# Where a side strand of projection panels runs among top-k selection and attention maps

**Profile.** How to read it: one execution, slowest core, us unless ns; L and a number is a source line. 1 busy time by engine, 2 the same in 40 slices (tenths; PEclk the granted TensorE clock), 3 DMA queues, 4 the chain that set the end, 5 groups by cost and what they waited for, 6 DMA issues and landing times.

```text
span 2476.7 us, 31957 instructions
## 1 busy us (share of the span) xinstructions
PE 2401.1 (97%) x12049; PEld 1936.8 (78%) x12056; DVE 1424.7 (58%) x2366; ACT 1019.7 (41%) x1732; POOL 273.8 (11%) x260
## 2 busy tenths in 40 slices
PE   8999899999999999999999999889999999999998
PEld 7877788888887788788888867767888777678886
DVE  3545565655655666566556459847533578666333
ACT  3656564332334444443233334444422344445223
POOL 0000011000001000000000136301100133111001
PEclk8999899999999999999999999999999999999999
DMA  4311002442433111124334312200222221102321
GB/s 181 108 51 43 1 10 85 153 145 105 151 129 101 60 52 60 52 102 153 128 122 151 119 60 69 69 29 32 94 95 101 77 74 63 43 27 77 102 94 51
DMA packets 58039, 211.77 MB, mean 86 GB/s; under 512 B 6432, under 2 KB 6560, under 8 KB 57888
## 3 DMA queue, kind: packets, MB, share of 16 engines
q1 hardware_dynamic: 57456, 208.86, 24.5%
q10 hardware_dynamic: 432, 0.85, 0.1%
HBM read 207.60 MB, written 2.10 MB: 85 GB/s over the span
## 4 chain that ended last, share of the span: by engine, by line
PE 84%; DVE 6%; issue 4%; ACT 4%; POOL 1%; DMA 0%; SPq 0%; ACTq 0%; DVEq 0%; POOLq 0%
PE bank L458 77%; PE last_bank L458 5%; PE bank L468 3%; DVE arena L1141 1%; DVE arena L2226 1%; DVE arena L2228 1%; ACT wparts L566 1%; DVE small L827 1%; ACT arena L815 1%; POOL rstd L625 0%; DMA cb_sb<-cb_dram 0%; DVE wparts L570 0%; ACT arena L2134 0%; DVE arena_r L584 0%; DVE arena L1002 0%
## 5 line engine op out<-in xcount | busy, mean ns | idle before, releaser
L458 PE MATMUL bank<-hT,wparts 128*128 128x512 f32 x5568 | 1348.3, 398 | 5.7 <-DMA cb_sb<-cb_dram 3.5
L458 PEld LDWEIGHTS bank<-hT,wparts 128*128 128x128 f32 x5568 | 1043.5, 190 | 240.0 <-issue 23.8
L570 DVE TENSOR_TENSOR wparts<-ring,wparts 128x1024 fp32r<-128x1024 f32 x290 | 366.8, 1265 | 427.1 <-ACT wparts L566 426.9
L458 PE MATMUL bank<-arena_r,wparts 128*128 128x512 f32 x2400 | 566.1, 396 | 0.0
L458 PEld LDWEIGHTS bank<-arena_r,wparts 128*128 128x128 f32 x2400 | 450.0, 188 | 108.5 <-DVE arena_r L600 0.3
L566 ACT ACTIVATE wparts<-ring 128x1024 fp32r<-128x1024 f32 x332 | 348.3, 1050 | 164.6 <-PE bank L458 132.4
L815 ACT ACTIVATE arena<-bank,small 128x128 f32<-128x128 f32 (+3 forms) x192 | 100.9, 526 | 143.0 <-DVE small L827 141.6
L468 PE MATMUL bank<-cf_sb,arena 128*128 128x128 f32 (+1 forms) x816 | 133.7, 282 | 18.0 <-DMA cf_sb<-cf_dram 4.9
L458 PE MATMUL last_bank<-arena 128*128 128x64 f32 x992 | 139.9, 279 | 9.0 <-DVE arena L850 4.5
L458 PEld LDWEIGHTS last_bank<-arena 128*128 128x128 f32 x992 | 131.4, 201 | 17.1 <-issue 9.5
L827 DVE TENSOR_REDUCE small<-bank 128x1 f32<-128x128 f32 (+3 forms) x192 | 93.5, 487 | 58.3 <-PE bank L458 46.5
(11 more groups left out here) (273 smaller groups left out, 2106.2 us busy)
## 6 DMA issues: line engine op xcount, KB each, us to landing
ring<-weights_dram SPq DMA_DIRECT2D x388, 512.0 KB, 3.4
arena<-x_dram SPq DMA_DIRECT2D x4, 512.0 KB, 5.9
out_dram<-arena SPq DMA_DIRECT2D x4, 512.0 KB, 4.0
rot<-rot_dram SPq DMA_DIRECT2D x1, 512.0 KB, 10.8
rot<-rot_dram ACTq DMA_DIRECT2D x1, 512.0 KB, 3.1
cf_sb<-cf_dram SPq DMA_DIRECT2D x1, 416.0 KB, 9.0
cb_sb<-cb_dram SPq DMA_DIRECT2D x1, 264.0 KB, 10.0
vecs<-vec_dram ACTq DMA_DIRECT2D x1, 258.5 KB, 5.8
```

What stands on the lines that cost most here:

```text
L458: i = pe.matmul(*args, **kw)
L570: eng.tensor_tensor(wparts[:, slot, 1, :, :], ring[:, p % RAW, :, :], wparts[:, slot, 0, :, :].bitcast(F32), ALU.subtract)\
```

**Old kernel.**

| | before |
|---|---|
| median of 3 runs | 2475.3 us (2474.42 to 2478.86) |
| the profiled execution's own time | 2478.57 us |
| its span | 2476.7 us |
| TensorE matmul busy | 2401.1 us, 97% |
| VectorE busy | 1424.7 us, 58% |
| ScalarE busy | 1019.7 us, 41% |
| GpSimd busy | 273.8 us, 11% |
| mean granted TensorE clock | 0.983 |

**Task.**

```python
h = _rmsnorm(x, norm_g) * (1.0 + scale[:, None, :]) + shift[:, None, :]
proj = h @ w_in
(q, k, v, g_att, qi, ki, wi, z, xbc, dt_raw, gl_att, gl_ssd) = _split_cols(proj, IN_SIZES)
...
# sparse attention, by blocks of 128 queries
dots = jnp.einsum('bqhd,bsd->bqhs', qib, ki32) * IDX_DIM ** -0.5
score = jnp.einsum('bqhs,bqh->bqs', jax.nn.relu(dots), wb)
score = jnp.where(admissible[None], score, NEG)
_, sel = lax.top_k(score, topk)            # topk = 128 of 512 keys
...
p = jax.nn.softmax(logits, axis=-1)        # over the chosen keys, 8 heads
o = jnp.einsum('bqhk,bqkd->bqhd', p, vg)
...
y_att = (o_att * jax.nn.silu(g_att)) @ w_branch_a
xbc = jax.nn.silu(_causal_dwconv(xbc, conv_w, conv_b))   # 4 taps, 12 chunks of 128
```

**Modification.**

`spread(a, b, c)` gives a list that mixes a steps of strand 0, b of strand 1 and c of strand 2 evenly. The change alters the counts of strand 0: 19 to 16 in part two, 14 to 11 in part three, 7 to 13 among the last 19 map steps. The order within each strand is the same.

```diff
             rounds, ahead = TOPK // 8, 4
             first = 3 * len(later) + 2 + 3 * EARLY - 4
             order = [1, 0] * 4 + spread(first, 8 + rounds + ahead)
-            order += spread(3 * 5 + 4, rounds - ahead, 8) + spread(3 * 4 + 2, rounds, 8) + spread(3 * 2 + 1, 0, 19)
+            order += spread(3 * 4 + 4, rounds - ahead, 8) + spread(3 * 3 + 2, rounds, 8) + spread(3 * 4 + 1, 0, 19)
             then(alternate(order, *strands))
```

**Predicted.** Part two and the nearly full map steps were taken as TensorE-bound, part three as VectorE-bound. Per layer -5 + 2.2 + 8, about 5 us at worst, 3.5 to 4 with later holes; twice that, 7 to 8: 2482 us, range 2475 to 2489.

**After the run.** The kernel now needs 0.67% more time.

The changed kernel takes 2491.43 us (median of 4 runs, 2489.65 to 2493.42) against 2475.36 us before: ratio 1.0067, 95% interval 1.0054 to 1.008, so 13 to 20 us slower.

The account below looks back on a forecast made before the run.

Parts of the forecast that it names:

- the main step: Both layers of the second block: two gate panels leave part three, where TensorE idles, for nearly full map steps, 8 us longer.
- Part two, the selection of the third query tile, is bounded by TensorE: TensorE busy 24.00 of 24 us, VectorE 20.04; losing one convolution panel shortens this part by about 5 us per layer.
- Part three, the selection of the last query tile, gains 2.2 us: VectorE, busy 32.10 of 33 us, takes on one convolution panel's three taps at 0.75 us: 2.2 us longer per layer.
- Part three loses nothing by giving up two gate panels: Last query tile's top-k: the TensorE work leaving did not bound it; VectorE did, with TensorE idle 3.1 us.
- The last nineteen map steps: They take in 11.6 us of TensorE work with 4.3 us of holes, perhaps 1 us staying: 8 us longer per layer.
- Gate panels would fill holes behind the maps as well: Later holes take gate panels too, so the loss per layer is 3.5 to 4 us, not about 5.
- The idle TensorE of part three might lose clock: TensorE's idle time in part three grows, and its clock, already 0.95 there, may dip further; no time given.
- A rival that ended at 2473 us: Panels fill the maps' exponential waits; parts two and three shrink by 4.9 us; two layers end 2 us earlier; no chance stated.

**Why the prediction was wrong.**

The prediction was slower by 7 us, 2482 us, at most 2489; it came out 16 us slower, at 2491.43 us. The direction was right, and so was the main step, that gate panels cost more beside the maps than beside the selection. The sum was less than half of what it had to be.

Main cause of the outcome: in each layer the change moves two gate panels from a stretch whose length VectorE's selection sets (the top-k of the last query tile) to one whose length TensorE's busy time sets (the last softmax maps, the map steps). With these two panels moved alone the kernel took 2493.86 us, ratio 1.0071, as much as the loss of the whole change: the selection stretch stayed at 35.7 us (35.4 before) with TensorE idle 10.3 us in place of 3.1, and the map steps went from 48.5 to 58.6 us. With the selection shortened to 128 keys in both kernels, the change cost 2 to 4 us in place of 16. With two thirds of the moved gates' matmuls left out, the kernel before did not change (ratio 1.0004), while the changed kernel came down from a ratio of 1.0067 to 1.0041.

Point by point, per layer:

- Part two, the selection of the third query tile, is bounded by TensorE and shortens by about 5 us with one convolution panel gone: this step failed, and it is the largest miss. Part two shortened by 2.0 and 2.8 us, and 1.1 us of that was a single VectorE instruction that no longer ran beside GpSimd. TensorE's work there fell by 4.0 and 4.8 us, but VectorE still had 35.5 us of work in 41.0 us, with all of its 18 taps (its multiply-adds for the convolution). The prediction had looked at a window of 24 us in which TensorE was full, out of 43; over the whole part VectorE was busy 36.7 us before, close behind TensorE's 39.2, and the two wait for each other in turn (TensorE 3.8 us for taps, VectorE 5.1 us for the convolution chunks that TensorE and ScalarE hand it).
- Part three, the selection of the last query tile, gains 2.2 us through three more taps on the bound engine: the size was off and the reason wrong. It grew by 3.6 and 3.8 us, and by 4.0 and 3.7 us when the convolution panel alone was moved. Between the masks that begin and end it there are nine taps in each of these three kernels; 3.0 us of the growth is VectorE standing idle until ScalarE has started a chunk for it. In the kernel before each chunk was ready in time.
- Part three loses nothing by giving up two gate panels, as TensorE did not bound it: right. With them moved alone it took 35.7 and 35.6 us, against 35.4 and 35.5 us.
- The last nineteen map steps take in 11.6 us of TensorE work, fill all but 1 us of their 4.3 us of holes, and grow by about 8 us. They grew by 7.7 and 6.1 us, but this near hit is partly luck. Only 39 of the 48 moved wide matmuls fell between the last mask and the last map; TensorE's busy time there rose by 8.8 and 7.3 us, and 1.1 us of holes was filled, not 3.3. With the gate panels moved alone all 48 fell there, 2.0 us of holes was filled, and the map steps grew by 10.1 and 10.5 us.
- Gate panels would fill holes behind the maps as well, so 3.5 to 4 us a layer in place of 5: wrong. The stretch behind the maps grew by 0.3 and 0.4 us.
- The idle TensorE of part three might lose clock: it did, from 0.95 to 0.87 and 0.91. No cost of it was seen there: part three had the same length at 0.96 with the convolution panel moved alone. In the map steps of one layer the clock was 0.97, and that layer's maps took 56.2 us against 54.5 us at 1.00; the sum had no term for this.
- A rival that ended at 2473 us needed the holes of the maps filled completely and parts two and three to shrink by 4.9 us together. Of the holes 4.0 us stayed, and with the full selection the two parts grew by 1.6 and 1.0 us. Only with the shortened selection did they shrink, by 3.6 us in one layer and 0.9 us in the other, and even there the map steps grew by more, 5.3 us.

The Trainium skill (Perfetto Trace Analysis, Optimization Strategies) says that where the matmul engine idles for other engines, those engines are to be made faster. This case agrees: shortening VectorE's rounds took part three from 35.4 to 30.8 us, while leaving out two thirds of two gate panels' matmuls there left it at 35.8 us.

**What to carry to other kernels.**

Before filler work is moved between stages, ask of each stage which engine's time sets its length over the whole stage, not over its fullest window: work taken from an engine that waits there gives nothing back, and the place that it goes to pays in full. Filler belongs where its engine waits; here two gate panels beside the selection were free and beside the maps cost 5 us each. An engine whose inputs come just in time looks busy throughout; let them come later and the same work shows idle time, here 3.0 us of VectorE for the same nine taps. And what looks like TensorE's limit in one window may be two engines waiting for each other in the whole stage.

**What the runs showed of the hardware.**

TensorE's granted clock falls after short stalls even in a kernel that keeps it busy 96% of the time. In part three of the changed kernel, where its longest wait was 3.3 us, TensorE was busy 3.72 of 8 us, and in the next window, though busy throughout, it had 0.71 of full speed, a mixture of its two levels of 1.2 and 2.4 GHz:

```profile
1588.00:1596.00 8.00, 3.72 (x22) 2.76 (x20) 6.88 (x15) 3.26 (x8) 2.36 (x1) 0.86 0.20 66
1596.00:1604.00 8.00, 8.00 (x36) 6.06 (x33) 6.07 (x17) 1.94 (x6) 0.00 (x0) 0.71 0.01 2
```

Where TensorE sets a stage's length, a lower clock costs time: with the moved gates cut to a third, the maps of one layer ran at 0.90 and took 53.8 us, those of the other at 0.97 and took 51.1 us, with the same 277 matmuls.

A VectorE instruction can stretch beside one of GpSimd. The mask of query tile 2 (128x384, float32 to bfloat16) took 0.36 us by itself and 1.45 us when it started inside a GpSimd subtraction of 2.41 us. That of query tile 1, with fewer columns (128x256), started 0.05 us behind the start of such a subtraction and took 2.50 us. Both ended 0.15 to 0.2 us behind the end of the subtraction.
